# Last two column blocks of u and gate worked by quarters, with the output weights loaded into the columns that they leave

**Trace summary.** The page is one execution under the profiler, slowest core; times in us unless marked ns, Lnnn a source line. Parts: engine busy times, 40 slices in busy tenths (PEclk is TensorE's granted clock), DMA queues, the critical chain, the costliest instruction groups (busy, mean ns, idle before and its releaser), DMA issues.

```text
span 1074.3 us, 18711 instructions; the slowest of 8 cores (1047.8 to 1074.3 us)
## 1 busy us (share of the span) xinstructions
PE 936.6 (87%) x6696; PEld 489.6 (46%) x6696; DVE 568.6 (53%) x968; ACT 531.8 (49%) x876; POOL 148.9 (14%) x177
## 2 busy tenths in 40 slices
PE   2779898989998698988876999699998799898997
PEld 1334445456554254444443444355555244454543
DVE  3688995346664464445558577154336243342342
ACT  3567776355766665655666523445554032322221
POOL 2200001001002000000000023211012023323300
PEclk9899999989998699997978799999999899898999
DMA  9951108229411100303010102965354979989932
GB/s 203 197 76 60 50 1 99 32 36 162 60 21 20 20 1 2 39 1 40 1 20 1 41 21 49 124 93 80 59 95 85 223 172 240 235 203 224 238 125 68
DMA packets 99671, 94.52 MB, mean 88 GB/s; under 512 B 6002, under 2 KB 80018, under 8 KB 99580
## 3 DMA queue, kind: packets, MB, share of 16 engines
q0 software_dynamic: 52928, 43.10, 30.0%
q1 hardware_dynamic: 46652, 50.22, 15.6%
HBM read 116.16 MB, written 20.24 MB: 127 GB/s over the span
## 4 chain that ended last, share of the span: by engine, by line
PE 59%; DMA 15%; ACT 9%; DVE 8%; issue 7%; POOL 1%; SPq 1%; DVEq 0%; ACTq 0%; POOLq 0%
PE pp L727 26%; PE pp L1096 9%; PE pp L994 4%; DMA o_ssm_s<-ar 3%; DMA ring<-w_in 3%; DMA hn<-w_out 3%; DMA ar<-ck 2%; ACT ar L1947 2%; PE pp L853 2%; DMA ar<-st_ssm 2%; PE pp L865 1%; DMA o_ssm_s<-hn 1%; PE pp L849 1%; PE pp L919 1%; PE pp L831 1%
## 5 line engine op out<-in xcount | busy, mean ns | idle before, releaser
L727 PE MATMUL pp<-hn,ring 128*128 128x512 bf16 (+1 forms) x1760 | 360.7, 358 | 21.6 <-ACT mix L1824 7.8
L727 PEld LDWEIGHTS pp<-hn,ring 128*128 128x128 bf16 x1760 | 153.3, 100 | 191.5 <-issue 43.2
L1294 DVE SCALAR_TENSOR_TENSOR mix<-pp,ar,mix 128x509 f32<-128x509 f32 (+1 forms) x144 | 97.8, 738 | 22.4 <-ACT mix L1768 21.9
L1096 PE MATMUL pp<-hn,mix 128*128 128x512 bf16 (+1 forms) x420 | 96.2, 381 | 0.0
L579 POOL TENSOR_TENSOR ar<-ar 128x1 f32<-128x1 f32 (+1 forms) x53 | 37.4, 706 | 384.3 <-DVE ar L1632 145.6
L1625 DVE TENSOR_TENSOR ar<-pp,ar 128x512 f32<-128x512 f32 (+1 forms) x34 | 23.2, 690 | 115.8 <-PE pp L1096 109.0
L1096 PE MATMUL pp<-ring,mix 128*128 128x512 bf16 (+1 forms) x300 | 74.8, 399 | 0.8 <-DVE ar L1625 0.8
L572 POOL DMA_DIRECT2D ring<-w_in x27 | 23.9, 889 | 307.0 <-PE pp L727 273.0
L1096 PEld LDWEIGHTS pp<-hn,mix 128*128 128x128 bf16 (+1 forms) x420 | 41.6, 99 | 50.0 <-issue 1.4
L994 PE MATMUL pp<-ring,hn 128*128 128x512 bf16 (+1 forms) x272 | 60.9, 383 | 0.5 <-ACT mix L1969 0.5
L1768 ACT ACTIVATE mix<-pp,ar 128x509 f32<-128x509 f32 (+1 forms) x48 | 37.4, 780 | 39.8 <-PE pp L727 39.5
(11 more groups left out here) (306 smaller groups left out, 1653.0 us busy)
## 6 DMA issues: line engine op xcount, KB each, us to landing
ring<-w_in POOLq DMA_DIRECT2D x27, 512.0 KB, 11.6
ar<-x_p SPq DMA_DIRECT2D x20, 512.0 KB, 8.8
ar<-ck POOLq DMA_DIRECT2D x16, 512.0 KB, 5.6
ar<-cv POOLq DMA_DIRECT2D x16, 512.0 KB, 8.9
y_p<-ar SPq DMA_DIRECT2D x16, 512.0 KB, 6.4
ar<-st_ssm SPq DMA_DIRECT2D x27, 256.0 KB, 7.6
o_ssm_s<-ar SPq DMA_DIRECT2D x27, 256.0 KB, 8.1
mix<-x_p SPq DMA_DIRECT2D x12, 512.0 KB, 7.5
```

Of the source, the lines that this page charges most:

```text
L727: ins = e.matmul(bank(b)[:, 0:n], w[:, k, (c % 2) * 128:(c % 2) * 128 + 128], hnT[:, k, lo:lo + n], start=k == 0, stop=k == 7)
L1096: ins = e.matmul(bank(b)[:L], mixT[:, k, i * 128:i * 128 + L], wout(k)[:, half * 512:(half + 1) * 512], start=k == 0, stop=k == 23)
L1294: e.scalar_tensor_tensor(to, row[:, 0:509 + kk] if q == 0 else row[:, kk:kk + 509], cwc[:, c, 1 + kk:2 + kk], to, ALU.mult, ALU.add).then_ ...
```

**Starting point.**

| | before |
|---|---|
| median of 3 runs | 1069.69 us |
| lowest to highest | 1068.87 to 1073.63 us |
| the profiled execution: its own time | 1075.87 us |
| its span (slowest of 8 cores, core 5) | 1074.3 us |
| spans of the 8 cores | 1047.8 to 1074.3 us |
| TensorE (PE) busy | 936.6 us, 87% |
| VectorE (DVE) / ScalarE (ACT) / GpSimd (POOL) busy | 568.6 / 531.8 / 148.9 us |
| mean granted TensorE clock, core 5 | 0.935 |
| DMA | 94.52 MB, mean 88 GB/s |

**Task.**

```
hn = rmsnorm(x)                                   # 2048 prompt + 64 sample tokens, 1024 wide
proj = hn @ w_in                                  # u, v, gate, z, xbc, dt, q, mem gate
A) u, v = gelu(u), layernorm(gelu(v)); a_out = u * (w_s @ v + b) * silu(gate)   # w_s 128 x 128, lower triangle, by group of 128 columns
B) xbc = silu(causal conv(xbc)); y, h_new = ssd_scan(x, dt, a, B, C, h0)
   b_out = group rmsnorm((y + d_skip * x) * silu(z))
C) c_out = softmax(q @ mem_k.T / 16) @ mem_v * silu(mem gate)       # 4 heads x 256, 256 memory tokens
y = x + concat(a_out, b_out, c_out) @ w_out       # 3072 -> 1024; then a final rmsnorm
```

**Patch.**

- The pairs 0 to 2 of u and gate are worked as before. The last pair (channel blocks 6 and 7) goes by column ranges: u 6, u 7, gate 6 and gate 7 of one quarter, then the next quarter.
- The output weights 10 to 23 go, one block of 128 rows at a time, into the `hn` columns of the quarter that gate 7 has left (four blocks a quarter, two in the last). The first two output tiles take the weights in the order 0 to 5, 10 to 23, 6 to 9.
- A sample piece comes every 3/2 half tiles over 26 half tiles, instead of every 7/5 over 24. Tile 14 now lies among the pieces, and behind the sample norm come tiles 16 and 15 at once.
- The state buffers 4 and 5 lie in `mix` columns of output tiles 0 and 1; the load of state 2 waits for these two tiles.
- The cached K and the weight blocks of u and gate are issued in another order.
- In the third phase the last two z units come behind the first scan front. In the fourth phase the query units of "turn" come with "attend", and the sample columns of a memory gate come up to three scan steps after its quarters.
- Helpers of the last phase (`junk`, `sG`, `scb`, `bmS`) move to other places.

```
--- before
+++ after
@@ -236,15 +236,17 @@
     Vb = [alloc(2048, BF16).rearrange("p (m e) -> p m e", m=2) for i in range(2)]
-    xs_at = top[0]
     xs_s = alloc(1024, BF16); sxE = alloc(1024, BF16); srh = alloc(256); decP = alloc(128); h0b = alloc(1024, BF16); h0T = alloc(1024, BF16)
-    h0 = [alloc(512) for i in range(4)] + [arf[:, xs_at // 4:xs_at // 4 + 512], hn[:, 15360:16384].bitcast(F32)]
+    h0 = [alloc(512).rearrange("p (a n) -> p a n", a=4) for i in range(4)]
     bvv = alloc(2048, BF16).rearrange("p (i c) -> p i c", i=8)
     us2 = alloc(64); srs = [alloc(64) for i in range(2)]
-    junk = hn[:, 14336:15360]; sG = hn[:, 15360:16384]; scb = hn[:, 16384:16512]; bmS = hn[:, 16512:16768]
+    bmS = alloc(256, BF16)
+    junk = hnT[:, 4:6, 1536:2048]; sG = [hnT[:, 6 + g, 1536:2048] for g in range(2)]; scb = hnT[:, 0:2, SMP:TT]
     pS = h0T.rearrange("p (a m) -> p a m", a=4)[:, 0:2, :]
     mixf3 = mixf.rearrange("p (c t) -> p c t", c=24)
+    h0 += [mixf3[:, 0:4, 0:128], mixf3[:, 20:24, 0:128]]
     sy, seR = mixf3[:, 4:12, 0:64], mixf3[:, 12:20, 0:64]
@@ -316,6 +318,11 @@
     V_TILES = list(range(12)) + [16] + list(range(12, 16))
+    GATES = [(c, q) for c in range(6) for q in range(5)] + [(c, q) for q in range(5) for c in (6, 7)]
+    W_ORDER = list(range(6)) + list(range(10, 24)) + list(range(6, 10))
@@ -363,9 +370,9 @@
             if h < 2:
-                fill = {("scores", 0): queries(h + 2, 0, 0), ("exp", 0): queries(h + 2, 0, 1), ("scores", 1): queries(h + 2, 0, 2), ("exp", 1): gates(h + 1, 0), ("turn", 1): queries(h + 2, 0, 3),
-                        ("scores", 2): queries(h + 2, 0, 4), ("exp", 2): queries(h + 2, 1, 0, 1), ("scores", 3): queries(h + 2, 1, 2), ("exp", 3): gates(h + 1, 1), ("turn", 3): queries(h + 2, 1, 3),
-                        ("attend", 3): queries(h + 2, 1, 4)}
+                fill = {("scores", 0): queries(h + 2, 0, 0), ("exp", 0): queries(h + 2, 0, 1), ("scores", 1): queries(h + 2, 0, 2), ("exp", 1): gates(h + 1, 0), ("attend", 1): queries(h + 2, 0, 3),
+                        ("scores", 2): queries(h + 2, 0, 4), ("exp", 2): queries(h + 2, 1, 0, 1), ("scores", 3): queries(h + 2, 1, 2), ("exp", 3): gates(h + 1, 1),
+                        ("attend", 3): queries(h + 2, 1, 3, 4)}
             elif h == 2:
@@ -384,11 +391,18 @@
-        order = []
+        order, rest, parts = [], [], 0
         for it in seq:
             if it[0] == "gated":
-                late = [it, ("mg", it[1], 4)]
+                assert not rest
+                late = [it]
+                rest, parts = [("mg", it[1], 4)], 0
                 continue
+            parts += it[0] in ("front", "state", "out")
+            if parts == 3:
+                order += rest
+                rest = []
             if it[0] not in ("front", "state", "out", "square", "exp"):
@@ -401,17 +415,17 @@
         seq = [("softmax", 0), ("first", 0, 5), ("softmax", 1), ("first", 5, 10), ("sfront", 0), ("first", 10, 17), ("sfront", 1), ("first", 17, 24), ("sfront", 2)]
-        for m in range(24):
+        for m in range(26):
             seq.append(("half", 2 + m // 2, m % 2))
...
                 seq.append(("sdiag",))
-            seq += [("stB", s) for s in range(16) if 7 * s // 5 + 1 == m]
-            seq += [("values", v) for v in range(16) if 7 * v // 5 + 1 == m]
-            seq += [("stA", s) for s in range(16) if 7 * s // 5 == m]
-            if m == 22:
+            seq += [("stB", s) for s in range(16) if 3 * s // 2 + 1 == m]
+            seq += [("values", v) for v in range(16) if 3 * v // 2 + 1 == m]
+            seq += [("stA", s) for s in range(16) if 3 * s // 2 == m]
+            if m == 24:
                 seq.append(("ssum",))
         seq.append(("snorm",))
-        return seq + [("half", i, half) for i in (14, 16, 15) for half in range(2)]
+        return seq + [("half", i, half) for i in (16, 15) for half in range(2)]
@@ -498,16 +512,15 @@
             if s == 2:
-                sp.wait_ge(*P.at("ss", "py"))
-                sp.wait_ge(*D.at("ss", "xdtE"))
+                sp.wait_ge(*P.at("out", 1, 1))
             if s >= 3:
                 sp.wait_ge(*O.at("st%d" % k, s - 3, half))
-            e.dma_start(out=h0[k].rearrange("p (a n) -> p a n", a=4), in_=st_ssm[s, 4 * half:4 * half + 4].rearrange("a p n -> p a n")).then_inc(*H.mark("h0_%d" % k, s, half))
+            e.dma_start(out=h0[k], in_=st_ssm[s, 4 * half:4 * half + 4].rearrange("a p n -> p a n")).then_inc(*H.mark("h0_%d" % k, s, half))
...
             sp.wait_ge(*D.at("st", s, "new", half))
-            e.dma_start(out=o_ssm_s[s, 4 * half:4 * half + 4].rearrange("a p n -> p a n"), in_=h0[k].rearrange("p (a n) -> p a n", a=4)).then_inc(*O.mark("st%d" % k, s, half))
+            e.dma_start(out=o_ssm_s[s, 4 * half:4 * half + 4].rearrange("a p n -> p a n"), in_=h0[k]).then_inc(*O.mark("st%d" % k, s, half))
@@ -613,29 +626,39 @@
                 load_keys(1)
-        for kind, n in BLOCKS[28:32]:
-            load(kind, n)
...
-            if j < 5:
-                po.wait_ge(*finished(*[b for b in BLOCKS if slot_of[b] == j][-1]))
-                dst = ring[:, j * 2048:(j + 1) * 2048]
-            else:
-                po.wait_ge(*P.at("proj", "gate", 7, 4))
-                dst = hn[:, (2 * j - 10) * 1024:(2 * j - 8) * 1024]
-            e.dma_start(out=dst.rearrange("p (k c) -> p k c", k=2), in_=w_out[j * 256:(j + 1) * 256, :].rearrange("(k p) c -> p k c", p=128)).then_inc(*W.mark("out%d" % j, j))
+            po.wait_ge(*finished(*[b for b in BLOCKS if slot_of[b] == j][-1]))
+            e.dma_start(out=ring[:, j * 2048:(j + 1) * 2048].rearrange("p (k c) -> p k c", k=2),
+                        in_=w_out[j * 256:(j + 1) * 256, :].rearrange("(k p) c -> p k c", p=128)).then_inc(*W.mark("out%d" % j, j))
+        def load_out_rows(q):
+            po.wait_ge(*P.at("proj", "gate", 7, q))
+            for k in range(10 + 4 * q, min(14 + 4 * q, 24)):
+                r = (k - 10) % 4
+                e.dma_start(out=hnT[:, 2 * r:2 * r + 2, q * 512:(q + 1) * 512], in_=w_out[k * 128:(k + 1) * 128, :].rearrange("p (h c) -> p h c", h=2)).then_inc(*W.mark("rows%d" % k, k))
+        load(*BLOCKS[28])
         for s in range(16):
...
                 load_keys(s)
+            if s in (2, 3):
+                load(*BLOCKS[27 + s])
+            if s == 3:
+                load(*BLOCKS[31])
             if s in (3, 5, 7):
                 load(*BLOCKS[32 + (s - 3) // 2])
-            if s == 14:
-                load_out(0)
-                load_out(1)
-        for j in range(2, 12):
-            load_out(j)
+            if s == 13:
+                for j in range(3):
+                    load_out(j)
+            if s >= 14:
+                load_out_rows(s - 14)
+        for q in (2, 3):
+            load_out_rows(q)
+        load_out(3)
+        load_out(4)
@@ -794,7 +817,7 @@
         for c in range(2, 8):
-            for q in range(5):
+            for q in range(5 if c < 7 else 3):
                 project("z", c, q, SEVEN)
@@ -875,6 +897,8 @@
         front(0)
+        for q in (3, 4):
+            project("z", 7, q, SEVEN)
         lift(0)
@@ -1051,13 +1075,28 @@
                 mixed(2 * n + cc, 4)
-        def wout(k):
+        for q in range(5):
+            project("u", 6, q, SEVEN)
+            project("u", 7, q, SEVEN)
+            if q < 4:
+                sample_keys(12 + q)
+            project("gate", 6, q, SEVEN)
+            project("gate", 7, q, SEVEN)
+            if q < 4:
+                sample_scores(12 + q)
+            if q > 0:
+                mixed(6, q - 1)
+                mixed(7, q - 1)
+        mixed(6, 4)
+        mixed(7, 4)
+        def wout(k, half):
             if k < 10:
-                return ring[:, (k // 2) * 2048 + (k % 2) * 1024:(k // 2) * 2048 + (k % 2) * 1024 + 1024]
-            return hn[:, (k - 10) * 1024:(k - 9) * 1024]
+                return ring[:, (k // 2) * 2048 + (k % 2) * 1024 + half * 512:(k // 2) * 2048 + (k % 2) * 1024 + half * 512 + 512]
+            q, r = (k - 10) // 4, (k - 10) % 4
+            return hnT[:, 2 * r + half, q * 512:(q + 1) * 512]
@@ -1080,12 +1119,13 @@
                         bs[i, half] = take(PROJ, ("out", i, half), (D, ("out", i, "res", half)))
-            for k in range(k0, k1):
-                pe.wait_ge(*W.at("out%d" % (k // 2), k // 2))
+            for n in range(k0, k1):
+                k = W_ORDER[n]
+                pe.wait_ge(*(W.at("out%d" % (k // 2), k // 2) if k < 10 else W.at("rows%d" % k, k)))
                 for i in range(2):
                     for half in range(2):
-                        ins = e.matmul(bank(bs[i, half]), mixT[:, k, i * 128:(i + 1) * 128], wout(k)[:, half * 512:(half + 1) * 512], start=k == 0, stop=k == 23)
-                        if k == 23:
+                        ins = e.matmul(bank(bs[i, half]), mixT[:, k, i * 128:(i + 1) * 128], wout(k, half), start=n == 0, stop=n == 23)
+                        if n == 23:
```

(53 more changed lines are left out.)

**Predicted.** TensorE was taken to bound the kernel, standing for data where the change acts. Gains of 11, 6.5, 4 and 3 us against costs of 3 and 1.5 us summed to minus 20 us: 1050 us, range 1041 to 1063 us.

**Effect.** Change in run time: -0.51%.

| | before | changed |
|---|---|---|
| median of 20 runs each | 1073.23 us | 1064.97 us |
| lowest | 1066.17 us | 1060.96 us |
| ratio to before, 95% interval | | 0.9949, 0.9929 to 0.9969 |
| span of the profiled execution | 1074.3 us | 1061.6 us |
| spans of the 8 cores | 1047.8 to 1074.3 us | 1049.3 to 1061.6 us |

The change is worth 0.5% (0.0051 x 1070 = 5.5 us), a quarter of the forecast 20 us, and the time lies above the range (0.9949 x 1069.7 = 1064.2 us). The ratio leaves out disturbed runs, which the medians contain.

What follows compares the result with a forecast made beforehand.

Steps and rivals of the forecast that it cites:

- moved z, queries and gate ends: Across the moved units: they fill part of TensorE's waits, such as 7.0 us for scan outputs; minus 3 us.
- The output weights quarter by quarter: Start of the output projection: weights loaded ahead of the last gate remove nearly all excess of the first two tiles; minus 11 us.
- The cached K behind one weight block instead of four: Cached K load: one weight block ahead of it instead of four takes 6.5 us off a wait of 6.8 us.
- table loads and the crowd before the softmax: Alternating gelu and silu each quarter costs ScalarE more table loads, and the last mixing crowds before the softmax; plus 1.5 us.
- The states' stretch: States' stretch: two more half tiles between pieces and earlier weight traffic give back half the lost clock and wait; minus 4 us.
- the exposed sample norm: Tile 16 straight behind the sample norm: TensorE stands 3 us until the norm's scaling ends.
- The rival named: DMA limits the states' stretch; time saved ahead returns as waits and lower clock: about 1076 us; chance of slower 0.04.

**Why the prediction was wrong.**

The direction was right and the size was not: forecast were 20 us, measured 5.5 us. One term had the wrong sign, and it is nearly the whole miss.

**Main cause: the moved gate ends, forecast as part of a gain of 3 us, cost some 13 us.** The step that failed is the prediction's term of minus 3 us for moved z, queries and gate ends: it took all of them as work that fills waits of PE, and put what ScalarE does with the gate ends at nothing, though it counted table loads in the u and gate stage. Each memory gate's unit for the 64 sample tokens is evacuated (read out of PE's bank by ScalarE) with silu, and ScalarE has to load another function table for silu than for exp. Behind the gate's quarters it shared their table; up to three scan steps later it stands alone between exponentials, and each one makes ScalarE load the silu table and then the exp table again, 1.283 us each, around 0.23 us of work. The stretch of group 1's scan and the attention had 12 table loads before and 26 after, and went from 217.8 to 229.1 us. With the gate ends alone put back it took 215.6 us and the kernel 0.9826 (0.9782 to 0.9869) of before. With the gate ends left where the change puts them but copied without silu, it took 216.0 us and the kernel 0.9802 (0.9765 to 0.9839) of before. That run leaves the silu of these columns out and changes nothing else. PE's waits for ScalarE in this stretch were 28.0 us before, 31.6 us changed, 23.4 us with the gate ends back and 20.4 us with the copy. So it is the tables and not the place of the matmuls. ScalarE is busy in only 53% of the span, but here it lies on the path: scores, maxima, exp, turn, attend on one side and the scan's exp on the other.

The Trainium skill, "ScalarE: Activation LUTs", section "Rules for kernel authors", says to group functions by table set and do all of one set before switching; by that rule, the 14 further loads in this stretch were to be expected. Its section "What ACT_TABLE_LOAD costs" gives about 1283 ns for the load and about 1380 ns more for a drain, 2.66 us a switch. The load agrees with this trace to the nanosecond. The drain does not show here:

```profile
422.24 1.07 ACT L1945 ACTIVATE ar<-pp 128x1024 bf16<-128x1024 f32 x1
423.33 1.28 ACT L1874 ACT_TABLE_LOAD   x1
424.62 0.60 ACT L1874 ACTIVATE ar<-pp 128x512 bf16<-128x512 f32 x1
```

The exp ends at 422.24 + 1.07 = 423.31, and the silu begins at 424.62: the whole switch is 1.31 us, and the measurement counts here. The same 1.31 us, at most 1.34, stand at all loads that follow their predecessor without a wait, on all eight cores. The 26 further ones are 34 us of ScalarE, of which the 14 in the scan stretch (14 x 1.283 = 18.0 us) cost the kernel some 13 us.

**The output weights quarter by quarter, forecast minus 11 us: right.** The first two tiles went from 36.6 to 25.5 us, 11.1 us. With the same placement but all 14 blocks loaded only after the last gate, they took 45.2 us and the kernel 1.008 (1.0034 to 1.0126) of before, so it is the early loading that saves it. (That run shows the cause and not the size: the last two blocks of the ring came late in it as well, which they did not before.)

**The cached K behind one weight block instead of four, forecast minus 6.5 us, with plus 1.5 us for table loads and the crowd before the softmax: gain too large, cost too small.** The wait went entirely, but u and gate together only went from 151.6 to 148.8 us (medians of the cores). The 6.8 us was the wait of the slowest core alone. On the eight cores it was 0.8 to 6.8 us, about 4.0 us in the median, and the stage took 146.9 to 155.0 us with it; changed, it took 148.8 us on all of them. At their end PE now waits 4.0 us for a bank that VectorE's last bias has to free (2.6 us before), and 1.1 and 0.2 us for the same at the last mixings: a column pair finished together leaves VectorE a queue of mixings. That is 2.7 us of waits against the 1.5 us allowed for. The median wait gone less these 2.7 us is 1.3 us, where 2.8 us were measured; the other 1.5 us were not traced to one wait. The eight further table loads here raised no wait of their own that the rows show.

**The states' stretch, forecast minus 4 us, and the exposed sample norm, plus 3 us: right in sum.** The granted clock rose from 0.95 to 0.99 and the wait for narrowed states fell from 8.1 to 2.9 us on the slowest cores (0.93 to 0.99, and 4.1 to 8.7 us, on the eight before; 0.99 to 1.00, and 0.9 to 4.0 us, after); the norm costs 3.6 us. From the first tiles to the end the net is 201.2 to 200.5 us, minus 0.7 where minus 1 was forecast. No run undid the spacing of the pieces alone, so its share is argued. With the weights loaded late the clock in this stretch was 0.99 to 1.00 as well, so it does not hang on the weight traffic being gone earlier, which the prediction gave as a second reason.

**Moved z and queries, the rest of minus 3 us.** The 7.0 us wait was also misread: its matmul is the attention's output, which stood behind the evacuation of queries, and not the scan's. Moving the queries did take it away: with the gate ends back it was 0.3 to 1.9 us, and 7.0 us on every core with the queries back as well. The 3.3 us for evacuated queries at the turns of the changed kernel belong to the gate ends: they stand there with the queries put back too (3.3 us), and neither with the gate ends back nor with these copied. But of the 4.1 us by which the moved queries shortened PE's waits for ScalarE, 3.2 us came back as waits for VectorE, and no net gain of either sign could be shown: putting the queries back changed the stretch by minus 1.5 us with the gate ends moved and by plus 5 us with them back, and the cores of one kernel differ by more than that. The z units left the first stage (2.3 us) and the next one grew by 2.7 us, with four more table loads in it, two of which go when the gate ends are put back.

**The rival named.** The forecast's way to the other side was that a DMA-limited stretch of the states takes back what is saved ahead of it. With the weights late, 4.1 of the 19.7 us lost at the first tiles were won back behind them, which is the most that it can claim; and in the changed kernel the clock of that stretch rose instead of falling. So it was not what took the gain here. No rival spoke of ScalarE's tables.

Over all seven stages, as medians of the cores, the differences add up to minus 7.3 us between the two profiled executions, against minus 5.5 us by the ratio of 20 runs each; the 4 us by which the first stage differs, in a part that the change does not touch, are more than that gap.

**What to carry to other kernels.**

When a diff moves a unit of work on the matmul engine, follow its result to the engine that evacuates it and look at which function stands before and behind it there: a small piece with another function that stands alone among its neighbours costs two table loads, 1.28 us each here, for 0.23 us of work. Read a wait on all cores before you count on it: here it was 6.8 us on the slowest core and 4.0 us in the median. An engine that is busy half of the time may still be on the path in the very stretch that gets the extra work. Fill waits with pieces whose evacuation needs no table of its own (a scaled copy, as the queries here), and keep the others beside their like; and give weights the columns that a stage leaves bit by bit, since waiting for its end costs the transfer and the clock as well.

**What the runs showed of the hardware.**

- A table load that is needed behind a wait is not done during the wait: at 557.36 us it began when the row maxima came, after 0.73 us of idle time. On the eight cores of the changed kernel 127 of 480 loads stand behind more than 0.3 us of idle time, and behind every load its activation begins within 0.02 us.
- Waits of 11.8 us in a stretch came with 19.7 us more time, at a granted clock of 0.69, against 0.85 with early loads; 1.00 is 2.4 GHz and the lower level 1.2 GHz.
- ScalarE's whole switch from exp to silu took 1.31 us from the end of one activation to the start of the next, 1.283 us of it the load.
- The DMA engines of the core were 0.97 busy at 230 GB/s over 130 us of the states' stretch while PE was 126.78 us busy at a clock of 0.99: nearly full transfer engines did not by themselves hold the matmuls up.
